# Two attention stages in groups of four: turns of one group, scores of the next, then values, in one order on all engines

### What is the reference?

```python
# first block: 8 query heads of 64, 2 key heads, 512 x 512 scores
sc = jnp.einsum('bhgqd,bhkd->bhgqk', qi, kh, preferred_element_type=F32)
p = jax.nn.softmax(sc, axis=-1).astype(vh.dtype)
return jnp.einsum('bhgqk,bhkd->bhgqd', p, vh)

# second block: 8 heads of 64, a window of 8 x 16 cells with a bias, and 256 context rows
p = jax.nn.softmax(jnp.concatenate([s_win, s_ctx], axis=-1), axis=-1).astype(v.dtype)
return (jnp.einsum('bhwrc,brwchd->bwhd', p_win, v_win)
        + jnp.einsum('bhwl,blhd->bwhd', p_ctx, vc))
```

### What was edited?

A second planner is added. With `groups=True` the list has the four turns of a group, the four scores of the next group, then the values of the first, and all three engines walk that list. Both attentions are given `groups=True`; the cross attention keeps its list. No instruction is added or removed, and the side jobs stay on the items they hang on.

```diff
+        def plan_by_groups(heads):
+
+            nj, units, _ = plan_attention(heads, 1)
+            part = lambda kind, n: [(kind, u) for u in range(n * T, min((n + 1) * T, len(units)))]
+            order = part("S", 0)
+            for n in range(len(units) // T):
+                order += part("T", n) + part("S", n + 1) + [("O", n)]
+            return nj, units, order
...
         def attention(heads, width, qk_at, v_at, dv, pbuf, ptbuf, o_out, step=1, late=True, turners=(act, dve), bias=None,
-                      turned_from=None, besides={}, outs=None, before_last_out=None, o_later=O_LATER, o_behind=(0, 0)):
+                      turned_from=None, besides={}, outs=None, before_last_out=None, o_later=O_LATER, o_behind=(0, 0), groups=False):
...
-            nj, units, order = plan_attention(heads, step, o_later)
+            nj, units, order = plan_by_groups(heads) if groups else plan_attention(heads, step, o_later)
...
-            scaled_out(lambda i, q: by_rows(ymixT[:, 4 + i, :], q.start // GRID_W, q.stop // GRID_W), False), step=2,
+            scaled_out(lambda i, q: by_rows(ymixT[:, 4 + i, :], q.start // GRID_W, q.stop // GRID_W), False), step=2, groups=True,
...
-            scaled_out(lambda i, q: obT[:, i, SHIFT + q.start:SHIFT + q.stop], True), step=2, bias=na_bias,
+            scaled_out(lambda i, q: obT[:, i, SHIFT + q.start:SHIFT + q.stop], True), step=2, groups=True, bias=na_bias,
```

### What does the profiler show before the change?

How to read it: one execution, slowest core, us unless ns; L and a number is a source line. 1 busy time by engine, 2 the same in 40 slices (tenths; PEclk the granted TensorE clock), 3 DMA queues, 4 the chain that set the end, 5 groups by cost and what they waited for, 6 DMA issues and landing times.

```text
span 1791.2 us, 21377 instructions
## 1 busy us (share of the span) xinstructions
PE 1673.3 (93%) x8793; PEld 971.9 (54%) x8793; DVE 591.1 (33%) x1067; ACT 460.5 (26%) x887; POOL 240.2 (13%) x116
## 2 busy tenths in 40 slices
PE   8999999999999989979889899899899999999998
PEld 6897686743434324324233243333376558978886
DVE  4997784541110201102002020010076461260074
ACT  5367725410000000000000000000074533363242
POOL 0004512000000000000000000000030674116430
PEclk9999999999999999999999999999999999999999
DMA  9334055379999999999999999999930105202121
GB/s 343 138 132 130 1 165 235 148 287 429 428 427 427 428 428 429 429 428 428 428 429 429 428 428 428 429 420 427 414 114 1 48 10 120 95 26 107 58 105 47
DMA packets 67733, 486.06 MB, mean 271 GB/s; under 512 B 10348, under 2 KB 20037, under 8 KB 41935
## 3 DMA queue, kind: packets, MB, share of 16 engines
q1 hardware_dynamic: 67663, 485.06, 67.0%
HBM read 482.64 MB, written 2.41 MB: 271 GB/s over the span
## 4 chain that ended last, share of the span: by engine, by line
PE 72%; DMA 19%; DVE 5%; issue 2%; ACT 2%; POOL 0%; POOLq 0%; ACTq 0%; SPq 0%; DVEq 0%
PE psum L594 20%; PE psum L2057 14%; DMA ring<-in_expert_w_gu 12%; PE psum L2142 10%; DMA ring<-in_expert_w_down 7%; PE psum L2040 3%; PE psum L2156 3%; PE psum L1650 2%; PE psum L3210 2%; PE psum L757 2%; PE psum L2886 2%; PE psum L735 2%; PE psum L722 2%; PE psum L2901 1%; PE psum L1785 1%
## 5 line engine op out<-in xcount | busy, mean ns | idle before, releaser
L2057 PE MATMUL psum<-ring,work_area 128*64 128x512 f32 x2048 | 455.0, 595 | 51.1 <-DMA ring<-in_expert_w_gu 50.8
L2057 PEld LDWEIGHTS psum<-ring,work_area 128*64 128x64 f32 x2048 | 142.7, 137 | 344.5 <-issue 251.9
L2142 PE MATMUL psum<-ring,work_area 128*64 128x512 f32 x1008 | 231.0, 607 | 8.3 <-DMA ring<-in_expert_w_down 6.3
L2260 DVE TENSOR_TENSOR work_area<-psum,work_area 128x512 f32<-128x512 f32 x32 | 20.6, 686 | 593.5 <-ACT work_area L2200 593.5
L2200 ACT ACTIVATE work_area<-psum 128x512 f32<-128x512 f32 x32 | 17.4, 595 | 521.6 <-PE psum L2057 521.6
L2142 PEld LDWEIGHTS psum<-ring,work_area 128*64 128x64 f32 x1008 | 73.4, 139 | 138.4 <-issue 124.2
L2458 POOL TENSOR_TENSOR hn<-x_res,extra 128x1024 f32<-128x1024 f32 x2 | 4.7, 2365 | 864.3 <-DVE x_res L2271 864.3
L2338 POOL TENSOR_TENSOR block_lo<-ring,part_hi 128x1024 fp32r<-128x1024 f32 x35 | 84.6, 2428 | 160.1 <-ACT part_hi L2331 159.7
L594 PE MATMUL psum<-h_hi,part_hi 128*128 128x512 f32 x240 | 93.9, 391 | 1.0 <-DVE hn L878 1.0
L594 PE MATMUL psum<-h_hi,block_lo 128*128 128x512 f32 x240 | 93.4, 389 | 0.0
L594 PE MATMUL psum<-h_lo,part_hi 128*128 128x512 f32 x240 | 93.4, 389 | 0.0
(11 more groups left out here) (533 smaller groups left out, 2755.3 us busy)
## 6 DMA issues: line engine op xcount, KB each, us to landing
ring<-in_expert_w_gu SPq DMA_DIRECT2D x128, 2048.0 KB, 31.4
ring<-in_expert_w_down SPq DMA_DIRECT2D x63, 2048.0 KB, 28.4
ring<-in_w_in SPq DMA_DIRECT2D x12, 2048.0 KB, 8.0
extra<-in_w_mod SPq DMA_DIRECT2D x4, 1536.0 KB, 10.3
ring<-in_w_out SPq DMA_DIRECT2D x3, 2048.0 KB, 12.6
hn<-in_w_mod SPq DMA_DIRECT2D x2, 1536.0 KB, 6.7
ring<-in_ca_wkv SPq DMA_DIRECT2D x2, 1024.0 KB, 9.3
x_res<-in_x SPq DMA_DIRECT2D x2, 1024.0 KB, 13.5
```

The lines of the kernel that those rows point to most:

```text
L2057: ins = pe.matmul(psum[h * 64:(h + 1) * 64, c, :], xsT[:, k, e * CAP:(e + 1) * CAP], w[:, (2 * c + h) * BANK:(2 * c + h + 1) * BANK], star ...
L2142: ins = pe.matmul(psum[n * 64:(n + 1) * 64, 6, :], hidT[b][:, j, h, :], w[:, j, n * BANK:(n + 1) * BANK], start=(q == 0 and j == 0), stop= ...
```

### What were the times without the change?

| | |
|---|---|
| median of three runs | 1792.53 us (1791.16, 1792.53, 1795.93) |
| span of the profiled execution | 1791.2 us; the run time that goes with it is the lowest, 1791.16 |
| TensorE busy | 1673.3 us, 93%, 8793 matmuls |
| VectorE, ScalarE, GpSimd busy | 591.1, 460.5, 240.2 us |
| first attention | 169.65 to 224.69 us |
| neighbourhood attention | 1553.63 to 1608.45 us |

### What did the forecast say?

TensorE's own sequence was taken to bound both attentions; first attention +2.0 us and neighbourhood attention -2.1 us summed to -0.1, giving 1792.4 us from a median of 1792.53, with a range of 1788 to 1796.

### Faster or slower?

The kernel needs nearly the same time, 0.18% more.

| | before | after |
|---|---|---|
| median of 18 runs each | 1791.57 us | 1795.30 us |
| span of the profiled execution | 1791.2 us | 1792.8 us |
| first attention, first scores to the start of the last O | 52.73 us | 56.98 us |
| neighbourhood attention, the same | 51.45 us | 50.88 us |
| between the stages | 1328.94 us | 1329.26 us |

The ratio is 1.0018, with an interval of 1.0011 to 1.0025: 3.2 us slower (2.0 to 4.5). That is inside my range and within the 0.3% that I called no change, but 18 runs resolve it, and I had put the sum at -0.1 us. The stages say the same as the runs: +4.25 - 0.57 = +3.7, within that interval. (The profiled spans differ by only 1.6 because the first attention began 2.38 us earlier in the profile of after, 167.27 against 169.65; what lies ahead of it is the same program.)

The account below looks back on a forecast made before the run.

Parts of the forecast that it names:

- start to scores 4: First attention: turn 3 waits for copy 0 and ends 0.55 later, so scores 4 to 7 start at 175.5.
- beat of group 5 (mLSTM): First attention: the mLSTM's sum and root delay copy 20, so turn 23 goes at 7.55 instead of 5.23, 2.3 us.
- wait ahead of the last O: End of both attentions: last O waits for turn 31's copy and the reciprocal, 0.8 us against 1.18 before.
- The side jobs on ScalarE: First attention: jobs among the exps delay the first copy and fourth turn; 7.4 us together, including group 5's mLSTM jobs.
- TensorE's clock: Rival, chance 0.04: the clock falls during transposes and waiting at four places, +8 to +16 us, 1800 to 1808.
- the stretch from T20 to T23: First attention, group 5: TensorE does only transposes and waiting for 4.1 us, where the clock rival might apply.
- Turns: four units 1.02 + 0.88 = 1.90: Both attentions: a block of four turns takes 1.90 us, each unit beyond the first two adding 0.44.
- It just fits: Neighbourhood attention: the fourth turn may go at 5.3 us after the scores' start, and TensorE gets there at 5.38.
- ScalarE's chain is longer than counted: Rival, chance 0.17: slack is 0.15 and 0.08 us, anything more is paid in 14 groups; 0.2 more gives +2 us.
- The row of 0.97: First attention before: one of two waits of about 1 us, read as TensorE being held up by side jobs.
- the switch: Both attentions: O now stands behind scores; 0 to 0.15 us each, taken as 0, with 0.15 kept for the range.
- GpSimd's wait for the mLSTM: Reciprocal moves to about 213, GpSimd ends near 217, TensorE asks for it at 226: covered by 9 us.

Follow-up runs that it names:

- e3: Changed kernel with ScalarE's roundings hung behind its second copy of the same group instead of behind exps; 0.9994 of the kernel before, first attention 52.49 us.
- e5: Changed kernel with only the mLSTM's sum and root moved one item later; 1.0014 of the kernel before, first attention 54.56 us.
- e2: Changed kernel with groups in the first attention alone, the neighbourhood attention in its old order; 1.0020 of the kernel before, first attention 56.99 us.
- e12: The changed kernel profiled once more, nothing altered; beat from scores 24 to scores 28 7.50 us, granted clock 0.52 behind turn 23.
- e4: Changed kernel with nine pairs of added score matmuls filling TensorE's wait ahead of turn 23; 1.0011 of the kernel before, that beat 6.26 us.
- e8: Changed kernel with VectorE and ScalarE swapping their turn copies in the neighbourhood attention alone; 1.0014 of the kernel before, that stage 50.53 us.
- e9: Changed kernel with mLSTM jobs later, roundings spread behind copies, and each group's fourth turn in its own unit's score bank; 0.9968 of the kernel before.
- e7: Kernel before, in its old order, with ScalarE's roundings moved behind copies and the mLSTM's jobs left in place; 1.0003 of the kernel before.

### Why was the prediction wrong by 3 us?

The mechanism held; three terms of the sum failed: the clock, put at nothing, four turns at 1.90, and the wait ahead of the last O at 0.8. By the steps of the prediction, from the scores' start to the last O, in us (the last beat of each stage counts to the end of its turns, taken as 2.05):

| term | predicted | measured after |
|---|---|---|
| first attention: start to scores 4 | 5.85 | 5.90 |
| beats of groups 1 to 4 with their jobs | 6.71, 7.56, 7.56, 6.18 | 6.74, 7.60, 7.60, 6.23 |
| beat of group 5 (mLSTM) | 8.11 | 8.34 |
| beat of group 6 | 6.18 | 7.51 |
| last beat, and the wait ahead of the last O | 5.81 + 0.8 | 5.95 + 1.11 |
| neighbourhood: start | 5.92 | 5.98 |
| six beats and one with the side job | 42.6 | 43.79 |
| wait ahead of the last O | 0.8 | 1.11 |

- **The side jobs on ScalarE were right.** The five beats that I worked out from the exps, the copies and the roundings came within 0.05 us of what they measured in groups 1 to 4, and 0.23 off in group 5. There copy 20 began 7.06 us after the scores, not 6.85, in ScalarE's timeline:

```profile
206.19 0.69 ACT L808 ACTIVATE ring<-psum,small 128x512 f32<-128x512 f32 x1 [1.00 <-DVE small L834]
...
206.99 1.28 ACT L1511 ACT_TABLE_LOAD   x1
...
208.40 1.07 ACT L432 ACTIVATE ring<-psum 128x512 f32<-128x512 f32 x2
```

  Exp 23 began 4.85 us after the scores and not 4.75, and the read of the exp's sum, some 0.1 between the exp and the table load, I had left out. e3 and e5 show that these jobs are the cause, by moving them.
- **TensorE's clock was a rival with 4%, and should have been in the sum.** I named the stretch from T20 to T23, and there it fell, in the kernel after and in e2, e3 and e12. It cost 1.25 us (e4, e8 and e12), not the +8 to +16 that the rival had: only one of the four places fell, and the clock was back before the next scores. It did not fall behind the waits of 1.54, nor at the stages' starts (1.00 in the scores and O behind each). The Trainium skill (TensorE: Matmul & The Clock Gate, Part 4: PE-mode transpose) says that the higher level does not engage for transposes. This trace goes with it at one place, where transposes and a wait stood for 4.45 us (205.23 to 209.68) and the clock fell in the scores behind them; it does not at turns 11 and 15, where 3.7 us of the same (183.82 to 187.51) left the clock at 1.00, nor in e8.
- **"Turns: four units 1.02 + 0.88 = 1.90" failed**, and with it "It just fits" in the neighbourhood attention. I priced the fourth unit like the third, 0.44, from a row that shows three units in three banks. The fourth has to come back to the first bank. From the rows of after: transposes from 1578.22, the copy from 1578.97 (0.75 later), and from a copy's start to the fourth turn 0.75 (186.21 to 186.96): 1.50 us. With the fourth turn and the way to the next scores, 0.55 (209.13 to 209.68), that is 2.05. Three turns alone take 1.35, the 1.90 of e9 less this 0.55. It is paid in each beat that has no other wait, about 0.15 seven times. The rival "ScalarE's chain is longer than counted", which had 0.2 us a group as +2, was near in size, though it is the bank's whole way round and not the exps. The row at 1578.97 and e9 tell the two apart.
- **The wait ahead of the last O was put at 0.8** by taking 0.4 off the old row "since nothing is left ahead of it on VectorE". The rows of both stages show 1.03 (1.11 as the table counts it): what was taken off was hardly there. That it is VectorE's copy of turn 31 and the reciprocal behind it goes with e8, where ScalarE copies that turn and the wait is 0.19.
- **Two readings were off without touching the sum.** The row of 0.97 is no side job's wait: e7 has it too with the roundings moved (1.01), long after the mLSTM's jobs; the mLSTM's is the 1.26 at 204.72. And turns ahead of O took 0.11 more in the rows named, not 0.13.
- **What was right besides:** four scores in 1.59 and, in the neighbourhood attention, 1.62 and 1.88 in turn (1.6 and 1.75 on average); O behind scores at 2.31, so that the switch costs nothing; that GpSimd's wait for the mLSTM stays covered (its two passes end at 216.38, TensorE goes on at 226.56); and that both stages' differences reach the end (1329.26 us between them, 1328.94 before).

Summed, in differences of the table's rows: the first attention is 2.25 us over my +2.0 (1.33 in group 6, 0.31 at the end, 0.23 in group 5, the rest in the blocks), the neighbourhood attention 1.55 over my -2.1. From -0.1 that makes +3.7.

My chances were also drawn too narrowly around "no change". I took 0.3% from the spread of three runs, and put into the sum only what the rows of before priced with certainty. That the time fell inside the range is owed to its width and not to the sum: of the 2.1 us forecast as gained in the neighbourhood attention 0.57 came, and the first attention lost twice what was forecast. Of the terms that I left at their lower bound, the clock, the fourth turn and the end all came out higher; a sum whose open terms nearly all lie on the side of slower is not a forecast of zero.

What stays open: what decides whether the clock falls behind turn 23. With the wait left empty it fell in four profiles of five, with matmuls in it in none of three, and the fifth, e8, has the first attention of the kernel after unchanged, with the same wait. That the matmuls hold it up is therefore likely, and not shown beyond doubt.

### What carries over to other kernels?

Putting like work together on the bounding engine pays (3.2 to 4.5 us here) only if the engine behind it is cleared at the same time: in the new order, look for what stands ahead of the instruction that frees a buffer, and move all that can wait behind it. When a group has more units than there are banks, price the last unit by the bank's way round (write, copy start, copy, signal) and not by the pace of the units before it. And a share of some 70% busy says nothing of room: ScalarE was idle for a third of the first attention after (busy 39.95 of 59.29 us) and still held TensorE up for 7 us.

### What did the runs show of the hardware that was not expected?

- The fall of the granted clock is not the same each time that one stretch is executed: behind a wait of 2.36 us between transposes the clock stood between 0.52 and 0.66 for the 3 to 4 us that followed in four profiles, and at 1.00 in a fifth. Ordinary score matmuls in the place of the wait kept it at 1.00 in three profiles.
- The stages repeat far better than the whole. The first attention in its new form took 56.98, 56.99 and 56.95 us in three profiles with the clock fallen (55.72 in e8, where it stayed up), while the 18 runs of before lie between 1789.77 and 1798.96 us. A change in a stage of 50 us is read to a tenth of a microsecond from its timeline, where 18 runs of each kernel leave an interval 2.5 us wide.
